# Softmax weights normalised on VectorE before the transposes, and high and low parts as one moving operand, in a neighbourhood attention on one core

### Which function is being tuned?

```python
def row_block(r):
    rs = row_start[r]
    q_r = lax.dynamic_index_in_dim(qg, r, axis=1, keepdims=False)
    k_win = lax.dynamic_slice_in_dim(kg, rs, kh, axis=1)[:, :, col_idx]
    v_win = lax.dynamic_slice_in_dim(vg, rs, kh, axis=1)[:, :, col_idx]
...
    s_loc = jnp.einsum('bqhd,biqjhd->bhqij', q_r, k_win, preferred_element_type=jnp.float32) * scale + bias
    s_ctx = jnp.einsum('bqhd,bchd->bhqc', q_r, k_c, preferred_element_type=jnp.float32) * scale
    s = jnp.concatenate([s_loc.reshape(b, NA_HEADS, GRID_W, kh * kw), s_ctx], axis=-1)
    p = jax.nn.softmax(s, axis=-1).astype(v_l.dtype)
...
    return jnp.einsum('bhqij,biqjhd->bqhd', p_loc, v_win) + jnp.einsum('bhqc,bchd->bqhd', p_ctx, v_c)

o = jnp.moveaxis(lax.map(row_block, jnp.arange(rows)), 0, 1).reshape(b, n, NA_WIDTH)
y_l = (o * jax.nn.silu(g_l)) @ w_out
...
x = x + gate[:, None] * y
return rms_norm(x, final_g)
```

### What does the change do?

VectorE multiplies the probabilities of a step by the reciprocal of their sum, in place, one step after the exponentials' turn and before they are transposed. TensorE's transposes that spread the reciprocals are gone. The high and low parts lie in one tile, and a single matmul streams both (twice the columns) into the two halves of an output bank, instead of two matmuls that add up in one half. The halves are brought together behind it: ScalarE copies 64x512 once in place of two copies of 64x256, VectorE adds 64x512 instead of 64x256, and GpSimd adds the high and low halves and then multiplies by the gate.

```diff
@@ -1743,7 +1743,7 @@
 KQ = 2 * STRIP_KEYS + 4 * 256
 
 
-def neighbourhood_and_out(c, io, consts, keys, bias0, w_hi, w_lo):
+def neighbourhood_and_out(c, io, consts, keys, bias0, parts, w_hi, w_lo):
 
 
     nc = c.nc
@@ -1754,11 +1754,10 @@
             g = c.sb("gate_in1", [P, 3, 256])
             bias = [bias0, *(c.sb(f"bias_set{i}", [P, HALVES, NKEYS]) for i in (1, 2))]
             prob = c.sb("nprob", [P, 3, NKEYS])
-            inv, o = (c.sb(f"n_{x}", [P, 256]) for x in ("inv", "o"))
+            o, joined = c.sb("n_o", [P, 256]), c.sb("n_joined", [P, 256])
         vs = c.sb("v_strip", [P, 2, 6, 256], F32R)
-        pthi, ptlo = c.sb("npt_hi", [P, 2, 12, P], F32R), c.sb("npt_lo", [P, 2, 12, P], F32R)
+        pt = c.sb("npt", [P, 2, 2, 12, P], F32R)
         ohi, olo = c.sb("on_hi", [P, 2, PAIRS, 256], F32R), c.sb("on_lo", [P, 2, PAIRS, 256], F32R)
-        half = consts["silu_pad"][:, :, :].rearrange("p k n -> p (k n)")
         x, work, gain = c.sb("x_strip", [P, D]), c.sb("x_work", [P, D]), c.sb("final_gain", [P, D])
         nm, sums, rec, ss, root, rinv = (consts["selector"][:, 8 * i:8 * i + 8] for i in range(6))
     with c.scope():
@@ -1767,10 +1766,10 @@
         gl, zero = c.sem("gain_in"), c.sem("bias_zeroed")
         qkl, vl = [c.sem(f"qk_in{i}") for i in range(2)], [c.sem(f"v_in{i}") for i in range(2)]
         bl = [c.sem(f"bias_in{i}") for i in range(3)]
-        qkd, mxd, expd, recd, td, hid, lod = (c.sem(x_) for x_ in (
-            "n_scores", "n_max", "n_exp", "n_recip", "n_turned", "n_pt_hi", "n_pt_lo"))
-        pvd, halfd, invd, sumd, gid, od, ohd, old = (c.sem(x_) for x_ in (
-            "n_pv", "n_half", "n_inv", "n_summed", "n_gate_inv", "n_gated", "n_o_hi", "n_o_lo"))
+        qkd, mxd, expd, recd, nmd, td, hid, lod = (c.sem(x_) for x_ in (
+            "n_scores", "n_max", "n_exp", "n_recip", "n_normed", "n_turned", "n_pt_hi", "n_pt_lo"))
+        pvd, halfd, sumd, jd, od, ohd, old = (c.sem(x_) for x_ in (
+            "n_pv", "n_half", "n_summed", "n_joined", "n_gated", "n_o_hi", "n_o_lo"))
         om, xl, x2d, sqd, rtd, rcd, outd, st = (c.sem(x_) for x_ in (
             "l_mm", "x1_in", "x2_half", "x2_squared", "x2_rooted", "x2_recip", "x_out", "x_stored"))
 
@@ -1847,7 +1846,7 @@
                                      io["vd"][i, r, FIRST_COL[s]:FIRST_COL[s] + KEY_W]).then_inc(vl[slot], 16)
                     sp.dma_start(vs[:, slot, 4:6, :].bitcast(F32), io["vc"][i]).then_inc(vl[slot], 16)
                     if u >= 3:
-                        sp.wait_ge(gid, 2 * (u - 3) + 2)
+                        sp.wait_ge(od, 2 * (u - 3) + 2)
                     sp.dma_start(g[:, u % 3, :], io["gl"][i, :, s * 256:s * 256 + 256]).then_inc(vl[slot], 16)
 
                 sp.sem_inc(qkl[0], 16)
@@ -1882,7 +1881,7 @@
                     _, _, _, f, _ = place(p)
                     b0, n, _ = turns(f, k)
                     if k == 0:
-                        pe.wait_ge(expd, p + 1)
+                        pe.wait_ge(nmd, p + 1)
                     if p:
                         pe.wait_ge(lod, 2 * (p - 1) + k + 1)
                     for b in range(n):
@@ -1892,17 +1891,11 @@
 
                 def product(gr, second):
                     _, _, a, _, slot = place(2 * gr)
-                    hi, lo = (t[:, gr % 2, :, :].rearrange("p j q -> p (j q)") for t in (pthi, ptlo))
-                    to = O[:, gr % 2, 0:256]
+                    split = pt[:, gr % 2, :, :, :].rearrange("p x j q -> p x (j q)")
+                    to = O[:, gr % 2, :].rearrange("p (x n) -> p x n", x=2)
                     if not second:
-                        pe.wait_ge(recd, 2 * gr + 2)
                         if gr >= 2:
                             pe.wait_ge(sumd, gr - 1)
-                            pe.wait_ge(invd, gr - 1)
-                        for r in range(2):
-                            at = (2 * gr + r) % 8
-                            pe.transpose(O[:, gr % 2, 256 + r * P:256 + (r + 1) * P],
-                                         rec[:, at:at + 1].broadcast_to([P, P]), consts["ident"][:, :])
                         pe.wait_ge(lod, 4 * gr + 4)
                         if gr % 2 == 0:
                             pe.wait_ge(vl[slot], 96 * (gr // 4 + 1))
@@ -1910,9 +1903,8 @@
                              [(2, 2, 0, 256), (0, 0, 0, P), (3, 3, P, P)]][second]
                     for n, (j, v, at, width) in enumerate(work_):
                         stat = vs[:, slot, v, a * P:(a + 1) * P]
-                        first, final = not second and n == 0, second and n == 2
-                        pe.matmul(to[:, at:at + width], stat, hi[:, 256 * j + at:256 * j + at + width], start=first, stop=False)
-                        last = pe.matmul(to[:, at:at + width], stat, lo[:, 256 * j + at:256 * j + at + width], start=False, stop=final)
+                        last = pe.matmul(to[:, :, at:at + width], stat, split[:, :, 256 * j + at:256 * j + at + width],
+                                         start=(not second and n == 0), stop=(second and n == 2))
                     if second:
                         last.then_inc(pvd, 1)
 
@@ -1956,16 +1948,15 @@
                     act.wait_ge(td, 2 * p + k + 1)
                     if k == 0 and f == 0 and p // 2 >= 2:
                         act.wait_ge(pvd, p // 2 - 1)
-                    act.copy(pthi[:, p // 2 % 2, j:j + 2 * n - 1:2, :],
+                    act.copy(pt[:, p // 2 % 2, 0, j:j + 2 * n - 1:2, :],
                              TB[:, k, 0:n * P].rearrange("p (b q) -> p b q", q=P)).then_inc(hid, 1)
 
                 def fold(gr):
                     _, _, a, _, _ = place(2 * gr)
                     act.wait_ge(pvd, gr + 1)
                     if gr >= 2:
-                        act.wait_ge(od, gr - 1)
-                    act.copy(inv[rows(a), :], O[rows(a), gr % 2, 256:512]).then_inc(invd, 1)
-                    act.copy(half[rows(a), :], O[rows(1 - a), gr % 2, 0:256]).then_inc(halfd, 1)
+                        act.wait_ge(jd, gr - 1)
+                    act.copy(parts[rows(a), :], O[rows(1 - a), gr % 2, :]).then_inc(halfd, 1)
 
                 def norm(tile):
                     act.wait_ge(x2d, 2 * tile + 2)
@@ -2033,22 +2024,25 @@
                                              scale=-1.0, scalar=3e38, op0=ALU.add, op1=ALU.min,
                                              accum_out=nm[:, p % 4:p % 4 + 1]).then_inc(mxd, 1)
 
-                def reciprocal(p):
+                def normalise(p):
                     dve.wait_ge(expd, p + 1)
                     dve.reciprocal(rec[:, p % 8:p % 8 + 1], sums[:, p % 8:p % 8 + 1]).then_inc(recd, 1)
+                    dve.wait_ge(recd, p + 1)
+                    dve.tensor_scalar(prob[:, p % 3, :], prob[:, p % 3, :], rec[:, p % 8:p % 8 + 1], None,
+                                      ALU.mult).then_inc(nmd, 1)
 
                 def low(p, k):
                     _, _, _, f, _ = place(p)
                     _, n, j = turns(f, k)
                     dve.wait_ge(hid, 2 * p + k + 1)
                     to = slice(j, j + 2 * n - 1, 2)
-                    dve.tensor_tensor(ptlo[:, p // 2 % 2, to, :], TB[:, k, 0:n * P].rearrange("p (b q) -> p b q", q=P),
-                                      pthi[:, p // 2 % 2, to, :], ALU.subtract).then_inc(lod, 1)
+                    dve.tensor_tensor(pt[:, p // 2 % 2, 1, to, :], TB[:, k, 0:n * P].rearrange("p (b q) -> p b q", q=P),
+                                      pt[:, p // 2 % 2, 0, to, :], ALU.subtract).then_inc(lod, 1)
 
                 def unite(gr):
                     _, _, a, _, _ = place(2 * gr)
                     dve.wait_ge(halfd, gr + 1)
-                    dve.tensor_tensor(half[rows(a), :], O[rows(a), gr % 2, 0:256], half[rows(a), :], ALU.add).then_inc(sumd, 1)
+                    dve.tensor_tensor(parts[rows(a), :], O[rows(a), gr % 2, :], parts[rows(a), :], ALU.add).then_inc(sumd, 1)
 
                 def residual(tile, b):
                     dve.wait_ge(om, 16 * tile + 8 * b + 8)
@@ -2073,13 +2067,13 @@
                     q = p - LAG
                     if p < STEPS:
                         biggest(p)
+                    if 0 <= p - 1 < STEPS:
+                        normalise(p - 1)
                     if p > OUT and (p - OUT) % 2 == 1 and (p - OUT) // 2 < STEPS // 2:
                         unite((p - OUT) // 2)
                     if 0 <= q < STEPS:
                         low(q, 0)
                         low(q, 1)
-                    if 0 <= p - 1 < STEPS:
-                        reciprocal(p - 1)
                     done = o_step(p - 1)
                     if done and done[2] == PAIRS - 1:
                         residual(done[0], done[1])
@@ -2095,17 +2089,16 @@
                     pool.memset(bias[i][:, :, 0:NCTX], 0.0).then_inc(zero, 1)
                 for gr in range(STEPS // 2):
                     s, i, a, _, slot = place(2 * gr)
-                    pool.wait_ge(invd, gr + 1)
```

(18 more changed lines are left out.)

### What did one profiled run look like?

How to read it: one execution, slowest core, us unless ns; L and a number is a source line. 1 busy time by engine, 2 the same in 40 slices (tenths; PEclk the granted TensorE clock), 3 DMA queues, 4 the chain that set the end, 5 groups by cost and what they waited for, 6 DMA issues and landing times. The chain is left out here.

```text
span 1636.0 us, 25862 instructions
## 1 busy us (share of the span) xinstructions
PE 1567.0 (96%) x9704; PEld 1352.1 (83%) x9704; DVE 797.8 (49%) x1880; ACT 784.9 (48%) x1804; POOL 308.5 (19%) x330
## 2 busy tenths in 40 slices
PE   6899999999999999989999999999998999999997
PEld 3677778897999999978877788889997888888886
DVE  4522212217888888844331211232214877766663
ACT  5321121217777777745541211222114887767772
POOL 1111201001222111101020000000910433333331
PEclk9999999999999999999999999999998999999999
DMA  9455502308111451043136566667657998888972
GB/s 362 141 172 175 180 26 84 116 33 258 24 23 24 140 170 50 17 129 98 57 101 187 176 180 180 194 189 228 187 152 243 312 316 248 263 253 242 267 207 65
DMA packets 202079, 264.52 MB, mean 162 GB/s; under 512 B 33394, under 2 KB 166084, under 8 KB 197828
## 3 DMA queue, kind: packets, MB, share of 16 engines
q1 hardware_dynamic: 199508, 254.49, 51.2%
q10 hardware_dynamic: 2448, 8.39, 2.0%
HBM read 193.62 MB, written 85.05 MB: 170 GB/s over the span
## 5 line engine op out<-in xcount | busy, mean ns | idle before, releaser
L1472 PE MATMUL p<-h_hi,w_hi 128*128 128x512 f32 (+1 forms) x448 | 168.2, 376 | 5.6 <-ACT g_stage L1587 2.5
L1473 PE MATMUL p<-h_lo,w_hi 128*128 128x512 f32 (+1 forms) x448 | 167.6, 374 | 0.0
L1474 PE MATMUL p<-h_hi,w_lo 128*128 128x512 f32 (+1 forms) x448 | 167.5, 374 | 0.0
L1065 ACT ACTIVATE prob<-S,nm,qk_inv 128x512 f32<-128x512 f32 (+1 forms) x208 | 146.3, 707 | 3.5 <-DVE nm L1001 3.5
L494 PE MATMUL pp<-h_hi,w_hi 128*128 128x512 f32 (+1 forms) x408 | 147.8, 362 | 0.0
L2032 DVE CUSTOM_DVE_ANT_0 nprob<-nS,bias_set 128x640 f32<-128x640 f32 x128 | 105.3, 823 | 81.5 <-PE nS L1878 57.7
L496 PE MATMUL pp<-h_hi,w_lo 128*128 128x512 f32 (+1 forms) x408 | 144.6, 354 | 0.0
L495 PE MATMUL pp<-h_lo,w_hi 128*128 128x512 f32 (+1 forms) x408 | 144.4, 354 | 0.0
L1959 ACT CAST npt_hi<-nTB 128x256 fp32r<-128x256 f32 (+1 forms) x256 | 102.4, 425 | 68.9 <-PE nTB L1889 66.5
L1077 ACT CAST pthi<-TB 128x512 fp32r<-128x512 f32 (+1 forms) x192 | 99.3, 517 | 63.0 <-PE TB L946 62.8
L1019 DVE TENSOR_TENSOR ptlo<-TB,pthi 128x512 fp32r<-128x512 f32 (+1 forms) x192 | 114.7, 597 | 29.7 <-ACT pthi L1077 27.9
(11 more groups left out here) (243 smaller groups left out, 4189.0 us busy)
## 6 DMA issues: line engine op xcount, KB each, us to landing
kq_scratch<-p_stage SPq DMA_DIRECT2D x128, 256.0 KB, 4.1
keys<-kq_scratch SPq DMA_DIRECT2D x32, 1024.0 KB, 5.4
bias_set<-bias_scratch SPq DMA_DIRECT2D x64, 384.0 KB, 6.9
wside<-in_mod_w SPq DMA_DIRECT2D x17, 1024.0 KB, 5.0
v_strip<-v_scratch SPq DMA_DIRECT2D x128, 128.0 KB, 5.8
bias_scratch<-bias_wide_scratch SPq DMA_DIRECT2D x16, 768.0 KB, 10.9
w_raw<-in_na_w_in SPq DMA_DIRECT2D x11, 1024.0 KB, 8.0
w_raw<-in_ga_w_in SPq DMA_DIRECT2D x9, 1024.0 KB, 5.4
```

The source lines that it names most:

```text
L1065: act.activation(prob[:, p % 5, a:a + n], S[:, score_bank(p, k), 0:n], ACT.Exp, bias=nm[:, p % 5:p % 5 + 1], scale=q_scale(h - 1, p) if p ...
L1472: pe.matmul(ps[:, bank, 0:width], whi[:, k, ws], hi[:, k, a:a + width], start=(k == 0), stop=False)
L1473: pe.matmul(ps[:, bank, 0:width], whi[:, k, ws], lo[:, k, a:a + width], start=False, stop=False)
L1474: last = pe.matmul(ps[:, bank, 0:width], wlo[:, k, ws], hi[:, k, a:a + width], start=False, stop=(k == KT - 1))
```

### What were the times without the change?

| what | value |
|---|---|
| median of 3 runs | 1636.37 us (1633.13 to 1645.58) |
| span of the profiled execution | 1636.0 us |
| TensorE matmul busy | 1567.0 us (96%) |
| VectorE busy | 797.8 us (49%) |
| ScalarE busy | 784.9 us (48%) |
| GpSimd busy | 308.5 us (19%) |
| mean DMA rate | 162 GB/s |

### What was predicted before the run?

VectorE was taken to nearly set the first 36 steps of the last stage and TensorE the later 92; after the change VectorE sets the early ones. +17 us early and +3 us late gave +20 us, 1656 us, range 1632 to 1690.

### What happened to the run time?

Run time went up by 1.2%.

The changed kernel took 1657.48 us (median of 8 runs) against 1637.47 us (median of 8) for the kernel before. The ratio is 1.0121, with a 95% interval of 1.0098 to 1.0145: slower by 1.2%, 20.0 us by the medians. One of the eight runs of the changed kernel took 3001.04 us, and the ratio leaves it out. The two profiled executions have spans of 1654.6 and 1636.0 us, 18.6 us apart.

What follows compares the result with a forecast made beforehand.

Steps and rivals of the forecast that it cites:

- VectorE's added work: Last stage, every step: VectorE's busy time rises from 1.90 to 2.58 us early and from 2.04 to 2.71 late.
- TensorE's saving: Last stage: two transposes and two of four 128-column products saved per two steps, 0.22 us a step, at most 20 us.
- The early steps: First 36 steps of the last stage, before the output projection joins: VectorE sets them, 2.16 to about 2.63 us, +17 us.
- The late steps: The 92 steps after the output projection joins: 2.85 to near 2.88 us, +3 us, with stalls around table loads and residuals.
- The multiplication at 0.49 us: VectorE's multiplication over 640 elements in each step: middle of 0.15 and 0.82 us, including any collision with GpSimd.
- two bounds: Limits for VectorE's 640-element multiplication: 0.15 us, the fixed part, and 0.82 us, by the slope of tensor operations.
- The wider unite: VectorE uniting 64x512 instead of 64x256: 0.69 us instead of 0.42, which adds 0.13 us a step.
- The faster side: Multiplication 0.3 us or less, late steps -18 us, early ones +9: 1627 us; faster by over 1% had chance 0.10.

### Why was the prediction right?

The forecast was 1656 us, from VectorE's added work, and 1657.48 us was measured. The cause is the one named: VectorE has more to do in each of the 128 steps, and it sets the pace of nearly all early ones and of most late ones. With the multiplication of the 640 probabilities taken out (the output is then left unnormalised), and the rest of the change kept, the kernel took 1634.18 us, 23.3 us less than the changed one. With high and low products added up in one half of the bank again, which takes 0.13 us a step from VectorE, half the width from ScalarE's copy and an addition from GpSimd, it took 1646.02 us, against 1658.35 for the same two matmuls into two halves: 12.3 us. The two prices overlap, as both draw on the same slack: with both taken out the kernel took 1635.72 us, no less than without the multiplication alone. With a second multiplication it took 1715.27 us in its one run, 58 us more.

- **TensorE's saving would turn into waiting.** This held, all but a little. With the moving operand split into two matmuls again, which gives TensorE back some 15 us of work, the kernel took 1658.35 us, 0.9 us more than the changed one, within the intervals. In the changed kernel TensorE stood 41.6 us ahead of its transposes, against 7.5 before. In the late steps without the addition of the two halves (the unite) TensorE still set the length, 2.72 us against 2.69 to 2.74 before; VectorE ended most of them waiting 0.34 to 0.45 us for its scores.
- **The early steps would go to 2.63 us, 17 us in all.** The steady early step came to 2.58 us, but the 36 steps lost 12.1 us, from 79.7 to 91.8. The rise in a steady step, 0.43 us, was near the forecast 0.45; the first eight steps of the stage, where the pipeline fills and other things are waited for, rose by 0.9 us together and the next eight by 2.8, and the sum had charged all 36 in full.
- **The late steps would go to 2.88 us, 3 us in all.** They lost 5.0 us, and that this is near 3 is luck. The forecast's late step before, 2.85 us, was neither the steady one, 2.72, nor the mean of all 91, 2.97 (270.1 us by 91), and its rise of 0.03 us was too small: the steady step rose by 0.12, to 2.84 us, and the 80 steps without late loads or a norm lost 12.7 us. Of that 6.5 us came back in the six steps in which TensorE had waited for late value and gate loads (5.5 us of waiting in the stage before, 0.7 after), and 1.2 in the five with a norm. The forecast had seen neither.
- **The multiplication at 0.49 us.** It measured 0.577 us on average, median 0.555. The forecast took the middle of two bounds, which was 15% low. The Trainium skill's page "VectorE: DVE Perf Modes", section "Mode 2×_2P — use both read ports for one tensor", says that a one-source operation in SBUF handles two elements a cycle even in fp32, which two-tensor operations can't. The measured 0.555 us, against the 0.82 that the two-tensor rows of 256 and 512 columns extend to, agrees.
- **The wider unite (VectorE's addition of the two halves) at 0.69 us, from 0.42.** It measured 0.685, from 0.419.
- **The faster side, 1627 us with a cheap multiplication and the late steps down by 0.2 us.** Even with no multiplication the kernel took 1634.18 us, 3.5 less than the 1637.72 of the kernel before beside it. The steady late step did fall by 0.17 us, but the loads of values and gate then ended 10.7 us of TensorE's idle time, against 5.5 before. So of TensorE's saving, 20 us on paper, 3.5 showed even without the multiplication. That the loads hold part of the rest back is read from the traces; no kernel with earlier loads was run.

The parts missed by 5 us too much early and 2 too little late, and 1.5 us outside the steps had not been counted. These errors partly cancel, so the total is closer than the parts were, and that is luck too.

### What carries over to other kernels?

Before work moves from an engine that is 95% busy to one that is 50% busy over the whole span, read the share of the second in the stage itself: here VectorE showed 49% on the page and 88% in the early steps, and the first 0.58 us a step cost 23 us and the next one 58. A saving on the engine that seems to bound a stage is worth only what lies between it and the next limit, and the next can be a load that has just been arriving in time, as the traces of the kernels without the multiplication suggest. Where an engine runs in order, the place of an added operation counts as well as its length: the same multiplication placed last in the step, behind the low parts, took 1704.77 us, 47 more than placed early, in part because it then ran beside GpSimd's work.

### What did the hardware show beyond what was expected?

A multiplication of 128x640 fp32 values by a per-partition scalar on VectorE, in place in SBUF, took 0.552 us at best and 1.11 us when GpSimd's 0.72 us operation on SBUF ran at the same time. In the changed kernel that was rare: 1.11 us once in 128 times, and 0.646 to 0.654 us beside GpSimd's last two operations 25 times (mean 0.577 us). With the multiplication placed behind the low parts, the mean was 0.760 us, 0.18 us a step more for VectorE over 128 steps, 23 of the 47 us if all of it stretched the step; this split wasn't tested by itself.

The effect went both ways. With the multiplication behind the low parts, GpSimd's multiplication by the gate began 0.03 to 0.06 us after VectorE's 31 times. In 27 of them VectorE's took 1.10 to 1.11 us and GpSimd's its usual 0.72; in four it was the other way round, as here:

```profile
1270.39 0.55 DVE L2031 TENSOR_SCALAR nprob<-nprob,selector 128x640 f32<-128x640 f32 x1
1270.45 1.08 POOL L2101 TENSOR_TENSOR n_o<-n_joined,gate_in 64x256 f32<-64x256 f32 x1
```

So the waiting is booked as busy time of the one that waits, and two starts this close don't tell which it will be. The last subtraction of GpSimd had a median of 0.736 us before the change and 0.862 after it. VectorE's operations that read PSUM were not stretched: the 128x384 subtraction of the changed kernel took a median of 0.549 us alone and 0.543 with GpSimd beside it. The Trainium skill's page "SBUF — State Buffer", section "Who interferes with whom", says that VectorE in a mode with two ports and GpSimd exclude each other from a shared pair of ports: whoever issues first has it for the whole instruction, and the other fully blocks. The 1.11 us beside 0.55 and the 1.08 beside 0.72 agree with the blocking; by the profile's starts VectorE was first in all 31, so these starts don't show the order of issue.

The form of the scalar has a price as well. Where the probabilities were multiplied twice, the first multiplication, by a value per partition, took a median of 0.553 us and the second, by the constant 1.0, 0.494 us, both counted where no GpSimd operation ran beside them.
